# The last tile of the final LayerNorm: expert rows summed by TensorE with gate diagonals, and one store for the last expert

## The chip, the cores and the metric

The kernel runs on one core of one Trainium2 chip. The metric is the device time of one execution in microseconds (us). Before the change it was 561.96 us, the median of 3 runs (561.93 to 562.87).

## What is computed

One inference step of one layer: attention heads and gated short convolutions side by side, an output projection, a first LayerNorm, a mixture of 16 experts of which each token takes two, and a second LayerNorm. There are 640 tokens (128 context, 512 sample) of 1024 elements. The end of it, which the change touches, cut from the reference:

```python
def _layer_norm(x, g, b):
    xf = x.astype(jnp.float32)
    mu = jnp.mean(xf, axis=-1, keepdims=True)
    var = jnp.mean(jnp.square(xf - mu), axis=-1, keepdims=True)
    return ((xf - mu) * lax.rsqrt(var + LN_EPS)).astype(x.dtype) * g + b
...
    e_p, e_idx = lax.top_k(e_prob, TOP_K)
    w = g_p * e_p / jnp.sum(e_p, axis=-1, keepdims=True)
...
    act = jax.nn.silu(a) * up * gate[:, :, None]
    return jnp.einsum("nef,efd->nd", act, w_exp_out).reshape(shape)
...
        xs = _layer_norm(ALPHA * xs + gf * _hier_moe(xs * (1 + cf) + sf, *moe_params),
                         ln2_g[l], ln2_b[l])
```

## The kernel before

The five engines run programs of their own, written out by hand in the order in which their instructions stand, with semaphores between them. `PS` is the accumulator memory (PSUM), eight banks of 512 f32; `uni`, `raw`, `g`, `small` are tiles in SBUF.

**Experts.** For each of the 16 experts GpSimd gathers 128 token rows, TensorE multiplies them with the expert's two weight matrices, ScalarE copies the 128 result rows out of PSUM (`y_copy`, L1015), and GpSimd stores them with an indirect DMA into `y_dram` (named `expert_rows` in the trace) at a place that a list gives: each token has two rows there, one in each of two pages (`store_rows`, L676). The last expert's result is copied by ScalarE in two halves (`last_y_copy`, L1021 and L1023) and stored by GpSimd in two indirect DMAs of half rows (`store_last`, L681), with a list of its own, `list_last`, that VectorE works out early (L1570).

**Final LayerNorm.** SyncE waits until all stores have landed, then issues ten gathers of 512 KB (L593): for each of the five tiles of 128 tokens, in the order of `T_ORDER`, the tile's rows of the first page, `fin_y[:, n, 0, :]`, and of the second, `fin_y[:, n, 1, :]`. Per tile n the work is:

- ScalarE multiplies the first rows with their gate (`weight_rows`, L1105); VectorE adds the second rows times theirs (`add_rows`, L1706), multiplies with the modulation vector and sums along the row (`gate_rows`, L1713), and works out the negative mean (`mean`, L1719).
- TensorE adds the residual: `residual(n)` (L2269) puts ALPHA times x1 into banks 2n and 2n+1, for tiles 0 to 3 ahead of everything else; `gated(n)` (L2275) adds the gated rows by a multiplication with the identity. It can start once `gate_rows(n)` is through.
- ScalarE squares and sums (`squares`, L1125) and takes the root (`deviation`, L1132); VectorE takes the reciprocal (`inverse`, L1384) and writes the centred rows times the gain (`centred`, L1725); ScalarE scales them (`scaled_rows`, L1112), and GpSimd adds them to the output, which holds the shift already (L719).
- The last tile, n = 4, has no bank: VectorE adds its residual itself (`last_tile`, L1733 to L1739), and SyncE stores it in two halves (L597).

TensorE's order is `residual(0)` to `residual(3)`, then `gated(0)` to `gated(3)`. VectorE's order for n = 0 to 4 is `gate_rows(n)`, `mean(n)`, `add_rows(n+1)`, `inverse(n-1)`, `centred(n-1)`, and at the end the last tile. ScalarE's is three weightings, then for each n `squares(n)`, `deviation(n)`, `weight_rows(n+3)`, `scaled_rows(n-1)`. Ahead of all that VectorE multiplies x1 with the first LayerNorm's gain (L1746) and adds its shift (L1750), tile by tile; `residual(n)` waits for that.

Of the kernel before, what the change touches and what calls it, by code (L numbers as in the profile page):

```python
# [5 lines left out]
def build(nc, ins, outs):  # L6
# [5 lines left out]
    i32 = mybir.dt.int32  # L12
    ALU = mybir.AluOpType
    ACT = mybir.ActivationFunctionType
# [5 lines left out]
    D = ins["x_sample"].shape[2]  # L20
    TOK = NS + NP
    P = 128
    KD = D // P
    NT = TOK // P
# [14 lines left out]
    CH = 512  # L39
# [33 lines left out]
    with ctx:  # L73
# [3 lines left out]
        def sem(name):  # L77
            return ctx.enter_context(nc.semaphore(name))
# [39 lines left out]
        def dap(t, offset, pattern):  # L118
            return bass.AP(tensor=t.tensor, offset=offset, ap=pattern)
# [75 lines left out]
        sil = uni[:, 8192:8192 + 3 * DE].rearrange("p (b n) -> p b n", b=3)  # L195
        lists = cols[:, 32:32 + 2 * (NE + MORE)].bitcast(i32).rearrange("p (a e) -> p a e", a=2)
        list_s, list_d = lists[:, 0, :], lists[:, 1, :]
        list_last = cols[:, 84:86].bitcast(i32)
        list_t = cols[:, 86:86 + NE + MORE]
        slot_f = uni[:, 9510:9510 + 2 * NT]  # L200
        hgT_hi = act_hi[:, 0:2 * D].rearrange("p (b k t) -> p b k t", b=2, k=KD)
# [7 lines left out]
        fin_v = raw[:, 0, :].rearrange("p (a d) -> p a d", a=4)  # L209
        fin_y = uni[:, 0:NT * 2 * D].rearrange("p (n a d) -> p n a d", n=NT, a=2)  # L210
        alpha_id = uni[:, 11264:11264 + P]
        nmax = small[:, 68:84].rearrange("p (b n) -> p b n", b=2)
        rsum = small[:, 8:24].rearrange("p (b n) -> p b n", b=2)
        rinv = small[:, 84:100].rearrange("p (b n) -> p b n", b=2)
# [103 lines left out]
        s_zero = sem("zeros_ready")  # L318
        s_g0h = sem("first_rows_hi_half_ready")
        s_g0l = sem("first_rows_lo_half_ready")  # L320
        s_x1b = sem("x1_shift_loaded")
        s_o0 = sem("first_expert_one_hot_ready")
        s_h2t = sem("h2_transposed")
        s_h2c = sem("h2_T_ready")
# [44 lines left out]
        s_aid = sem("alpha_identity_ready")  # L369
        s_x1 = sem("x1_ready")  # L370
        s_xg = sem("x1_times_gain")
        s_x1g = sem("x1_gain_loaded")
        s_sq = sem("squares_summed")
        s_fz = sem("final_rows_with_residual")
        s_fu = sem("final_rows_times_gain")
# [51 lines left out]
        def cond_of(t):  # L427
            return 1 if t == NT - 1 else 0
# [9 lines left out]
        def _(sp):  # L438
# [138 lines left out]
            sp.dma_start(fin_v[:, 2, :], dap(ins["ln2_g"], 0, [[0, P], [1, D]])).then_inc(s_fv, 16)  # L577
            sp.wait_ge(s_hgt, NE - 1)
            sp.dma_start(x1_gain, dap(ins["ln1_g"], 0, [[0, P], [1, D]])).then_inc(s_x1g, 16)
            sp.dma_start(x1_shift, dap(ins["ln1_b"], 0, [[0, P], [1, D]])).then_inc(s_x1b, 16)  # L580
            sp.dma_start(fin_v[:, 3, :], dap(ins["ln2_b"], 0, [[0, P], [1, D]])).then_inc(s_fv, 16)
            sp.wait_ge(s_olo, NE)
            sp.wait_ge(s_slot, 1)
            sp.wait_ge(s_rows_all, 1)
            sp.wait_ge(s_yst[0], 16 * (NE // 2))
            sp.wait_ge(s_yst[1], 16 * (NE // 2 - 1))
            sp.wait_ge(s_yl, 32)
            for n, t in enumerate(T_ORDER):
                if n == 2:
                    sp.wait_ge(s_xg, NT)  # L590
# [14 lines left out]
        def _(pool):  # L605
# [70 lines left out]
                pool.indirect_dma_start(y_dram, bass.IndirectOffsetOnAxis(ap=list_d[:, c:c + 1], axis=0), y_sb[:, c % 2, :], None,  # L676
                                        bounds_check=2 * PAGE - 1, oob_is_err=False).then_inc(s_yst[c % 2], 16)

            def store_last(h):
                pool.wait_ge(s_ya, NE + h)  # L680
                pool.indirect_dma_start(y_dram.rearrange("r (h d) -> (r h) d", h=2),  # L681
                                        bass.IndirectOffsetOnAxis(ap=list_last[:, h:h + 1], axis=0),
                                        y_sb[:, 1, h * CH:(h + 1) * CH], None,
                                        bounds_check=4 * PAGE - 1, oob_is_err=False).then_inc(s_yl, 16)

            for c in range(1, NE + 4):
                if c < NE:
# [3 lines left out]
                        nc.gpsimd.memset(small[:, 102:103], 0.0).then_inc(s_gi, 1)  # L691
                if 4 <= c < NE + 3:
                    store_rows(c - 4)
            for h in range(2):
                store_last(h)
            more = overflow_chunks(pool)
            with pool.If(more > 0):
                pool.wait_ge(s_lc, 3)
# [24 lines left out]
        def _(act):  # L723
# [352 lines left out]
            with act.If(more > 0):  # L1076
                act.wait_ge(s_hot, 2)
                act.wait_ge(s_lt, 1)
                act.wait_ge(s_yl, 32)
                with act.Fori(0, more) as i:  # L1080

                    e = act.value_load(over_i[0:1, bass.ds(i + 1, 1)], min_val=0, max_val=NE - 1)
                    act.wait_ge(s_wlo, i + (E0 + NE))
                    act.wait_ge(s_wlp, i + NE)
                    act.wait_ge(s_olo, i + NE)
                    act.dma_start(raw_slot(1), we_in[e].rearrange("(p k) n -> p k n", p=P)).then_inc(s_ovw, 16)
                    act.dma_start(raw_o[:, 1, :].rearrange("p (k n) -> p k n", k=2),
                                  we_out[e].rearrange("(p k) n -> p k n", p=P)).then_inc(s_ovw, 16)
                    act.wait_ge(s_ovw, 32 * i + 32)
                    act.wait_ge(s_hid, i + NE)  # L1090
                    nc.scalar.activation(w_hi[:, 1, 0:4 * CH], raw[:, 1, 0:4 * CH], ACT.Copy).then_inc(s_whi, 1)
                    nc.scalar.activation(w_hi[:, 1, 4 * CH:8 * CH], raw[:, 1, 4 * CH:8 * CH], ACT.Copy).then_inc(s_whp, 1)
                    act.wait_ge(s_y, i + NE)
                    nc.scalar.activation(wo_hi, raw_o[:, 1, :].rearrange("p (k n) -> p k n", k=2), ACT.Copy).then_inc(s_ohi, 1)
                    gathered_hi(i + NE, 1)
                    half_tanh(i + NE, 1)
                    act_hi_copy(i + NE, 1)

                    act.wait_ge(s_y, i + (NE + 1))
                    nc.scalar.activation(y_sb[:, 1, :], PS[:, 6:8, :].rearrange("p a n -> p (a n)"), ACT.Copy).then_inc(s_ya, 1)  # L1100
# [32 lines left out]

            nc.scalar.activation(small[:, 92:93], eps, ACT.Sqrt)
            act.wait_ge(s_slot, 1)
            for n in range(3):
                weight_rows(n)
            for n in range(NT):
                if n == NT - 1:
                    scaled_rows(n - 1)  # L1140
                squares(n)
                deviation(n)
                if n + 3 < NT:
                    weight_rows(n + 3)
                if 1 <= n < NT - 1:
                    scaled_rows(n - 1)
# [3 lines left out]
        def _(dve):  # L1150
# [413 lines left out]
            for h in range(2):  # L1564
# [1 line left out]
                dve.wait_ge(s_g0h, h + 1)  # L1566
                V.tensor_tensor(hgT_lo[:, 0, ks, :], PS[:, h, :].rearrange("p (k t) -> p k t", k=4),
                                hgT_hi[:, 0, ks, :].bitcast(fp32), ALU.subtract).then_inc(s_g0l, 1)
            for h in range(2):
                V.tensor_scalar(list_last[:, h:h + 1], PS[:, 7, NE - 1:NE], 2.0, 2.0 * AWAY + h, ALU.mult, ALU.add)  # L1570
            V.tensor_scalar(list_d[:, 0:NE], PS[:, 7, 0:NE], AWAY, None, ALU.add).then_inc(s_lc, 1)
            dve.wait_ge(s_gi, 1)
            first_wlo_quarter(6).then_inc(s_wlp, 1)
# [134 lines left out]

            def gate_rows(n):

                dve.wait_ge(s_fs, n + 1)
                y1 = fin_y[:, n, 0, :]
                V.tensor_tensor_reduce(out=y1, in0=y1, in1=fin_v[:, cond_of(T_ORDER[n]), :], scale=1.0, scalar=0.0,  # L1713
                                       op0=ALU.mult, op1=ALU.add, accum_out=moe_sum[:, n:n + 1]).then_inc(s_fm, 1)

            def mean(n):
# [23 lines left out]
                                           op1=ALU.add).then_inc(s_finl, 1)  # L1740

            V.tensor_scalar(alpha_id, ident, ALPHA, None, ALU.mult).then_inc(s_aid, 1)
            dve.wait_ge(s_x1g, 16)
            dve.wait_ge(s_xn, NT)
            for t in T_ORDER:
                V.tensor_tensor(x1[:, t, :], x1[:, t, :], x1_gain, ALU.mult).then_inc(s_xg, 1)  # L1746
            dve.wait_ge(s_x1b, 16)
            dve.wait_ge(s_xg, NT)
            for n, t in enumerate(T_ORDER):
                V.tensor_tensor_reduce(out=x1[:, t, :], in0=x1[:, t, :], in1=x1_shift, scale=1.0, scalar=0.0, op0=ALU.add,  # L1750
# [5 lines left out]
            for n in range(NT + 1):  # L1756
                if n < NT:
                    gate_rows(n)
                    mean(n)
                if n + 1 < NT:  # L1760
                    add_rows(n + 1)
                if 1 <= n < NT:
                    inverse(NT + n - 1)
                    centred(n - 1)
# [4 lines left out]
        def _(pe):  # L1769
# [508 lines left out]
            pe.wait_ge(s_aid, 1)  # L2278
            for n in range(NT - 1):
                residual(n)  # L2280
            for n in range(NT - 1):
                gated(n)


def constants():
# [52 lines left out]
```

## Time and profile before

| | us |
|---|---|
| median of 3 runs | 561.96 (561.93 to 562.87) |
| profiled execution, its own time | 562.78 |
| its span | 560.9 |
| TensorE busy | 513.3 (92%) |
| VectorE busy | 442.5 (79%) |
| ScalarE busy | 272.8 (49%) |
| GpSimd busy | 103.1 (18%) |

The span runs from the first to the last recorded event on the core; the execution's own time has some 2 us around it. Busy time is counted by instruction, as a share of the span. In the profile's rows PE is TensorE's matmuls, PEld its weight loads, DVE is VectorE, ACT is ScalarE, POOL is GpSimd and SP is SyncE; times stand from the start of the span.

### The profile page before, as it was taken

To read this page: it belongs to the slowest core of one execution; us is meant where nothing else is said; L and a number is where in the kernel's file an instruction comes from. 1 tells how busy PE (TensorE), PEld (TensorE's weight loads), DVE (VectorE), ACT (ScalarE), POOL (GpSimd) and SP (SyncE) were. 2 spreads that over 40 slices of the span, in tenths; PEclk is the share of its full clock that TensorE was granted. 3 is DMA by queue.
4 is the path that set the end of the run, shared out by engine and by line. 5 is a ranking of instruction groups with operands and counts; after the bars stand their busy time and mean duration, and the time that the engine had idled before them with its cause. 6 is when DMAs were issued, how large, how long until landed. Compare 5 with 4: busy or idle time off the path is not lost.

```text
span 560.9 us, 8109 instructions
## 1 busy us (share of the span) xinstructions
PE 513.3 (92%) x3142; PEld 421.7 (75%) x3142; DVE 442.5 (79%) x720; ACT 272.8 (49%) x378; POOL 103.1 (18%) x114
## 2 busy tenths in 40 slices
PE   4999999999999997888999999999999999999670
PEld 1679999997899995666787787877888887777220
DVE  3216999989799406998559878979999988897895
ACT  2327502021221316887612215559888887784363
POOL 0005700012000001221000000213534242412301
PEclk9999999999999999999999999999999999999786
DMA  8997996629786622128099119649999999968567
GB/s 299 387 386 227 236 354 206 226 78 296 265 282 242 183 46 57 40 58 240 24 331 328 55 45 366 249 130 332 382 388 390 402 380 385 377 255 313 218 232 161
DMA packets 55743, 138.17 MB, mean 246 GB/s; under 512 B 8311, under 2 KB 17074, under 8 KB 49816
## 3 DMA queue, kind: packets, MB, share of 16 engines
q1 hardware_dynamic: 43704, 114.87, 57.8%
q0 software_dynamic: 9120, 20.80, 12.8%
q10 hardware_dynamic: 2880, 1.98, 1.2%
q8 instruction: 25, 0.41, 0.3%
q14 instruction: 14, 0.11, 0.1%
HBM read 127.61 MB, written 18.10 MB: 260 GB/s over the span
## 4 chain that ended last, share of the span: by engine, by line
PE 48%; DVE 25%; DMA 12%; issue 8%; ACT 5%; POOL 0%; DVEq 0%; SPq 0%; POOLq 0%; ACTq 0%
DMA uni<-in_w_expert_out 9%; PE PS L1872 7%; PE PS L1873 7%; PE PS L1877 7%; PE PS L1774 5%; PE PS L1776 5%; PE PS L1775 5%; DVE uni L1212 4%; DVE act_lo L1520 2%; PE PS L1801 2%; DMA raw<-in_w_ada 2%; PE PS L2269 2%; DVE PS L1322 1%; PE PS L1794 1%; ACT act_hi L991 1%
## 5 line engine op out<-in xcount | busy, mean ns | idle before, releaser
L1774 PE MATMUL PS<-w_hi,act_hi 128*128 128x512 f32 x256 | 103.6, 405 | 1.6 <-DVE act_lo L1541 0.9
L1776 PE MATMUL PS<-w_hi,act_lo 128*128 128x512 f32 x256 | 100.1, 391 | 0.0
L1775 PE MATMUL PS<-w_lo,act_hi 128*128 128x512 f32 x256 | 99.9, 390 | 0.0
L1872 PE MATMUL PS<-act_hi,w_hi 128*128 128x320 f32 x320 | 97.5, 313 | 0.2 <-issue 0.2
L1873 PE MATMUL PS<-act_lo,w_hi 128*128 128x320 f32 x320 | 96.4, 309 | 0.0
L1212 DVE SCALAR_TENSOR_TENSOR uni<-raw,uni 128x512 f32<-128x512 f32 x112 | 75.3, 747 | 1.3 <-DMA raw<-in_w_ada 1.3
L1877 PE MATMUL PS<-act_hi,w_lo 128*128 128x320 f32 x320 | 72.9, 309 | 0.0
L1448 DVE TENSOR_TENSOR w_lo<-raw,w_hi 128x2048 fp32r<-128x2048 f32 x28 | 64.0, 2285 | 1.0 <-ACT w_hi L981 0.7
L1872 PEld LDWEIGHTS PS<-act_hi,w_hi 128*128 128x128 f32 x320 | 60.1, 188 | 4.0 <-issue 2.8
L1873 PEld LDWEIGHTS PS<-act_lo,w_hi 128*128 128x128 f32 x320 | 60.1, 188 | 0.0
L1774 PEld LDWEIGHTS PS<-w_hi,act_hi 128*128 128x128 f32 x256 | 48.1, 188 | 13.6 <-issue 2.7
L981 ACT ACTIVATE w_hi<-raw 128x2048 fp32r<-128x2048 f32 x28 | 53.6, 1915 | 6.5 <-DMA raw<-in_w_expert_in 6.4
L1776 PEld LDWEIGHTS PS<-w_hi,act_lo 128*128 128x128 f32 x256 | 48.1, 188 | 10.5
L1775 PEld LDWEIGHTS PS<-w_lo,act_hi 128*128 128x128 f32 x256 | 48.2, 188 | 8.8
L736 ACT ACTIVATE w_hi<-raw 128x2048 fp32r<-128x2048 f32 x14 | 26.4, 1914 | 57.9 <-PE PS L1877 48.9
L1877 PEld LDWEIGHTS PS<-act_hi,w_lo 128*128 128x128 f32 x320 | 53.5, 188 | 0.0
L676 POOL DMA_INDIRECT expert_rows<-uni,cols x15 | 27.4, 1824 | 84.5 <-ACT uni L1015 84.5
L1520 DVE TENSOR_TENSOR act_lo<-uni,act_hi 128x2048 fp32r<-128x2048 f32 x14 | 32.1, 2293 | 6.9 <-ACT act_hi L991 6.9
L649 POOL DMA_DIRECT2D uni<-bias_windows x24 | 15.8, 665 | 115.3 <-DVE small L1322 114.9
L1178 DVE TENSOR_TENSOR w_lo<-raw,w_hi 128x2048 fp32r<-128x2048 f32 x14 | 31.6, 2286 | 5.3 <-ACT w_hi L736 5.3
L1322 DVE CUSTOM_DVE_ANT_1 PS<-PS,uni 128x512 f32<-128x512 f32 x32 | 21.5, 711 | 16.5 <-issue 15.7
L669 POOL DMA_INDIRECT uni<-h_rows,cols x15 | 26.3, 1753 | 32.9 <-PE PS L2177 17.1
(274 smaller groups left out, 874.6 us busy)
## 6 DMA issues: line engine op xcount, KB each, us to landing
raw<-in_w_expert_in SPq DMA_DIRECT2D x28, 1024.0 KB, 12.7
raw<-in_w_ada SPq DMA_DIRECT2D x20, 1024.0 KB, 7.4
uni<-in_w_expert_out SPq DMA_DIRECT2D x16, 1024.0 KB, 11.3
raw<-in_w_in SPq DMA_DIRECT2D x12, 1024.0 KB, 9.8
uni<-expert_rows SPq DMA_DIRECT2D x10, 512.0 KB, 7.3
uni<-in_w_ada SPq DMA_DIRECT2D x4, 1024.0 KB, 14.6
raw<-in_w_out SPq DMA_DIRECT2D x4, 1024.0 KB, 6.0
w_lo_before_subtraction<-in_w_expert_in SPq DMA_DIRECT2D x4, 1024.0 KB, 7.4
```

Of the source, the lines that this page charges most:

```text
L676: pool.indirect_dma_start(y_dram, bass.IndirectOffsetOnAxis(ap=list_d[:, c:c + 1], axis=0), y_sb[:, c % 2, :], None, bounds_check=2 * PAGE ...
L981: nc.scalar.activation(w_hi[:, b, half], loaded, ACT.Copy).then_inc((s_whi, s_whp)[h], 1)
L1178: V.tensor_tensor(w_lo[:, i % 2, half], raw[:, SLOT["w", i], half], w_hi[:, i % 2, half].bitcast(fp32), ALU.subtract).then_inc(s_wlo, 1)
L1212: V.scalar_tensor_tensor(out=acc, in0=w, scalar=cond[:, k, j:j + 1], in1=acc, op0=ALU.mult, op1=ALU.add).then_inc(s_adl, 1)
L1448: V.tensor_tensor(w_lo[:, b, half], loaded, w_hi[:, b, half].bitcast(fp32), ALU.subtract).then_inc((s_wlo, s_wlp)[h], 1)
L1520: V.tensor_tensor(ol, raw_o[:, b, :].rearrange("p (k n) -> p k n", k=2), oh.bitcast(fp32), ALU.subtract).then_inc(s_olo, 1)
L1774: T.matmul(out, lh, rh, start=first, stop=False)
L1775: T.matmul(out, lh, rl, start=False, stop=False)
L1776: return T.matmul(out, ll, rh, start=False, stop=last)
L1872: T.matmul(out, a, h_hi[:, k, sl], start=f, stop=False)
L1873: T.matmul(out, a, h_lo[:, k, sl], start=False, stop=False)
L1877: mm = T.matmul(out, b, h_hi[:, k, sl], start=False, stop=l)
```

## The change

Three things change, and the lists and semaphores that go with them.

- The last expert's 128 rows go out in one indirect store of whole rows, once both halves are copied; `list_last` goes.
- For the last tile (n = 4) ScalarE's `weight_rows(4)` and VectorE's `add_rows(4)` go. ScalarE builds two 128x128 matrices with the two gates of each token on their diagonal, `gate_diag`, ahead of its weightings. TensorE multiplies the last tile's first and second rows with them into banks 0 and 1 (`sum_last`), four matmuls between `gated(1)` and `gated(2)`. Banks 0 and 1 held tile 0, so `sum_last` waits for `centred(0)` (`s_fu`) and `squares(0)` (`s_sq`), for the diagonals, and for both of the last tile's gathers. `gate_rows(4)` reads PSUM.
- The loads of the first LayerNorm's gain and shift signal one semaphore, and VectorE waits for both ahead of the gain.

```diff
-            def store_last(h):
-                pool.wait_ge(s_ya, NE + h)
-                pool.indirect_dma_start(y_dram.rearrange("r (h d) -> (r h) d", h=2),
-                                        bass.IndirectOffsetOnAxis(ap=list_last[:, h:h + 1], axis=0),
-                                        y_sb[:, 1, h * CH:(h + 1) * CH], None,
-                                        bounds_check=4 * PAGE - 1, oob_is_err=False).then_inc(s_yl, 16)
+            def store_last():
+                pool.wait_ge(s_ya, NE + 1)
+                pool.indirect_dma_start(y_dram, bass.IndirectOffsetOnAxis(ap=list_d[:, NE - 1:NE], axis=0), y_sb[:, 1, :], None,
+                                        bounds_check=2 * PAGE - 1, oob_is_err=False).then_inc(s_yl, 16)
...
             act.wait_ge(s_slot, 1)
+            act.wait_ge(s_wlo, E0 + NE)
+            act.wait_ge(s_wlp, NE)
+            for c in range(2):
+                a = nc.scalar.activation(gate_diag[:, c, :], ident, ACT.Copy, scale=gates[:, c, NT - 1:NT])
+            a.then_inc(s_last_sum, 1)
...
-                if n + 3 < NT:
+                if n + 3 < NT - 1:
                     weight_rows(n + 3)
...
-            for h in range(2):
-                V.tensor_scalar(list_last[:, h:h + 1], PS[:, 7, NE - 1:NE], 2.0, 2.0 * AWAY + h, ALU.mult, ALU.add)
...
             def gate_rows(n):
 
-                dve.wait_ge(s_fs, n + 1)
                 y1 = fin_y[:, n, 0, :]
-                V.tensor_tensor_reduce(out=y1, in0=y1, in1=fin_v[:, cond_of(T_ORDER[n]), :], scale=1.0, scalar=0.0,
+                if n < NT - 1:
+                    dve.wait_ge(s_fs, n + 1)
+                    rows_sum = y1
+                else:
+                    dve.wait_ge(s_last_sum, 2)
+                    rows_sum = PS[:, 0:2, :].rearrange("p a n -> p (a n)")
+                V.tensor_tensor_reduce(out=y1, in0=rows_sum, in1=fin_v[:, cond_of(T_ORDER[n]), :], scale=1.0, scalar=0.0,
                                        op0=ALU.mult, op1=ALU.add, accum_out=moe_sum[:, n:n + 1]).then_inc(s_fm, 1)
...
-            dve.wait_ge(s_x1g, 16)
+            dve.wait_ge(s_x1g, 32)
...
-                if n + 1 < NT:
+                if n + 1 < NT - 1:
                     add_rows(n + 1)
...
-            for n in range(NT - 1):
-                gated(n)
+            def sum_last():
+
+                n = NT - 1
+                pe.wait_ge(s_fu, 1)
+                pe.wait_ge(s_sq, 1)
+                pe.wait_ge(s_last_sum, 1)
+                pe.wait_ge(s_fy[n], 16)
+                pe.wait_ge(s_fy2[n], 16)
+                for h in range(2):
+                    for c in range(2):
+                        mm = T.matmul(PS[:, h, :], gate_diag[:, c, :], fin_y[:, n, c, h * CH:(h + 1) * CH], start=c == 0, stop=c == 1)
+                mm.then_inc(s_last_sum, 1)
+
+            gated(0)
+            gated(1)
+            sum_last()
+            gated(2)
+            gated(3)
```

TensorE's last instructions before the change (`g` holds x1, `uni` the gathered rows, `const` the identity), with what each waits for:

```order
2165 L2275 MATMUL PS<-uni,const 128x512 [waits rows_gated]
2166 L2275 MATMUL PS<-uni,const 128x512
2167 L2275 MATMUL PS<-uni,const 128x512 [waits rows_gated]
2168 L2275 MATMUL PS<-uni,const 128x512
2169 L2275 MATMUL PS<-uni,const 128x512 [waits rows_gated]
2170 L2275 MATMUL PS<-uni,const 128x512
2171 L2275 MATMUL PS<-uni,const 128x512 [waits rows_gated]
2172 L2275 MATMUL PS<-uni,const 128x512
```

The same place with the change:

```order
2167 L2279 MATMUL PS<-uni,const 128x512 [waits rows_gated]
2168 L2279 MATMUL PS<-uni,const 128x512
2169 L2295 MATMUL PS<-uni,raw 128x512 [waits final_rows_gathered_4,gate_diagonals_and_last_sum_ready,second_rows_gathered_4,squares_summed,final_rows_times_gain]
2170 L2295 MATMUL PS<-uni,raw 128x512 x3
2171 L2279 MATMUL PS<-uni,const 128x512 [waits rows_gated]
2172 L2279 MATMUL PS<-uni,const 128x512
2173 L2279 MATMUL PS<-uni,const 128x512 [waits rows_gated]
2174 L2279 MATMUL PS<-uni,const 128x512
```

The four matmuls of the sum (`raw` holds the diagonals) stand ahead of the gated products of tiles 2 and 3, which keep their own waits.

VectorE before the change, from the gate of tile 3 to the gate of tile 4:

```order
627 L1713 ISA uni,small<-uni,raw 128x1024 [waits rows_summed]
628 L1713 ISA small 128x1
629 L1719 SCALAR_TENSOR_TENSOR small<-small 128x1 [waits rows_gated]
630 L1706 SCALAR_TENSOR_TENSOR uni<-uni,gates 128x1024 [waits second_rows_gathered_4,first_rows_weighted]
631 L1384 RECIPROCAL small<-small 128x1 [waits std_ready]
632 L1725 SCALAR_TENSOR_TENSOR uni<-PS,small,raw 128x1024 [waits vector_chain]
633 L1713 ISA uni,small<-uni,raw 128x1024 [waits rows_summed]
```

And with the change:

```order
626 L1718 ISA uni,small<-uni,raw 128x1024 [waits rows_summed]
627 L1718 ISA small 128x1
628 L1724 SCALAR_TENSOR_TENSOR small<-small 128x1 [waits rows_gated]
629 L1386 RECIPROCAL small<-small 128x1 [waits std_ready]
630 L1730 SCALAR_TENSOR_TENSOR uni<-PS,small,raw 128x1024 [waits vector_chain]
631 L1718 ISA uni,small<-PS,raw 128x1024 [waits gate_diagonals_and_last_sum_ready]
```

The add of the last tile is gone, and the reciprocal of tile 2 follows the mean of tile 3; the last gate takes its input from PSUM.

## Rows read from the trace of the kernel before

**Rows 1.** Chain of waits in order of time: start us, us, engine, tile, line.
```profile
524.54 9.95 PE PS L2269 x16
...
538.07 1.28 DVE uni L1725
...
540.55 3.66 PE PS L2275 x4
...
544.29 1.21 ACT uni L1125 x2
```

**Rows 2.** Busy time by stretch; behind the engines: PEclk, DMA share, GB/s.
```profile
537.10:540.50 3.40, 0.83 (x2) 0.00 (x0) 2.99 (x5) 3.33 (x8) 0.00 (x0) 1.00 0.85 333
540.50:543.90 3.40, 3.35 (x4) 1.18 (x4) 3.33 (x5) 1.88 (x2) 0.93 (x1) 0.50 0.00 1
543.90:547.30 3.40, 2.28 (x5) 0.68 (x4) 3.30 (x7) 2.97 (x5) 0.21 (x2) 1.00 0.87 131
```

**Rows 3.** Timeline, TensorE: start us, us, engine, line, operation, [idle before <-releaser].
```profile
534.33 0.19 PEld L2275 LDWEIGHTS PS<-uni,const 128*128 128x128 f32 x1 [0.24 <-issue]
534.33 3.60 PE L2275 MATMUL PS<-uni,const 128*128 128x512 f32 x8
534.76 0.19 PEld L2275 LDWEIGHTS PS<-uni,const 128*128 128x128 f32 x1 [0.24 <-issue]
...
541.57 0.34 PEld L2275 LDWEIGHTS PS<-uni,const 128*128 128x128 f32 x1 [0.52 <-issue]
542.42 0.34 PEld L2275 LDWEIGHTS PS<-uni,const 128*128 128x128 f32 x1 [0.52 <-issue]
```

**Rows 4.** Timeline, VectorE.
```profile
537.87 0.16 DVE L1384 RECIPROCAL small<-small 128x1 f32<-128x1 f32 x1 [0.37 <-ACT small L1132]
...
544.54 1.28 DVE L1706 SCALAR_TENSOR_TENSOR uni<-uni,gates 128x1024 f32<-128x1024 f32 x1
545.86 0.17 DVE L1384 RECIPROCAL small<-small 128x1 f32<-128x1 f32 x1
```

**Rows 5.** Gathers: timeline of first and tenth issue; tenth, ninth, eighth, us to landing.
```profile
525.56 0.33 SPq L593 DMA_DIRECT2D uni<-expert_rows  x1
530.00 0.45 SPq L593 DMA_DIRECT2D uni<-expert_rows  x1
...
uni<-expert_rows SPq DMA_DIRECT2D x1, 512.0 KB, 11.4
uni<-expert_rows SPq DMA_DIRECT2D x1, 512.0 KB, 9.9
uni<-expert_rows SPq DMA_DIRECT2D x1, 512.0 KB, 9.1
```

**Rows 6.** Last stores: timeline, ScalarE and GpSimd; us to landing, whole rows, half rows.
```profile
515.83 1.02 ACT L1015 ACTIVATE uni<-PS 128x1024 f32<-128x1024 f32 x1
517.62 1.69 POOL L676 DMA_INDIRECT expert_rows<-uni,cols  x1 [6.88 <-ACT uni L1015]
519.49 0.60 ACT L1023 ACTIVATE uni<-PS 128x512 f32<-128x512 f32 x1 [0.70 <-PE PS L1776]
521.90 1.97 POOL L681 DMA_INDIRECT expert_rows<-uni,cols  x1 [0.30 <-issue]
...
expert_rows<-uni,cols POOLq DMA_INDIRECT x1, 3.9
expert_rows<-uni,cols POOLq DMA_INDIRECT x1, 3.6
```

**Rows 7.** What covers the rest: timeline, SyncE, VectorE, ScalarE; shift's us to landing.
```profile
508.65 0.52 SPq L580 DMA_DIRECT2D uni<-in_ln_b  x1
...
517.26 5.76 DVE L1746 TENSOR_TENSOR g<-g,uni 128x1024 f32<-128x1024 f32 x5
...
529.13 1.15 ACT L1105 ACTIVATE uni<-uni,gates 128x1024 f32<-128x1024 f32 x1 [6.98 <-DMA uni<-expert_rows]
...
uni<-in_ln_b SPq DMA_DIRECT2D x1, 512.0 KB, 8.0
```

More of the change, by code:

```diff
@@ L197, in build @@
         list_s, list_d = lists[:, 0, :], lists[:, 1, :]
-        list_last = cols[:, 84:86].bitcast(i32)
         list_t = cols[:, 86:86 + NE + MORE]
@@ L211, in build @@
         alpha_id = uni[:, 11264:11264 + P]
+        gate_diag = raw[:, 1, 0:2 * P].rearrange("p (c t) -> p c t", c=2)
         nmax = small[:, 68:84].rearrange("p (b n) -> p b n", b=2)
@@ L320, in build @@
         s_g0l = sem("first_rows_lo_half_ready")
-        s_x1b = sem("x1_shift_loaded")
+        s_last_sum = sem("gate_diagonals_and_last_sum_ready")
         s_o0 = sem("first_expert_one_hot_ready")
@@ L371, in build @@
         s_xg = sem("x1_times_gain")
-        s_x1g = sem("x1_gain_loaded")
+        s_x1g = sem("x1_gain_and_shift_loaded")
         s_sq = sem("squares_summed")
@@ L579, in _ @@
             sp.dma_start(x1_gain, dap(ins["ln1_g"], 0, [[0, P], [1, D]])).then_inc(s_x1g, 16)
-            sp.dma_start(x1_shift, dap(ins["ln1_b"], 0, [[0, P], [1, D]])).then_inc(s_x1b, 16)
+            sp.dma_start(x1_shift, dap(ins["ln1_b"], 0, [[0, P], [1, D]])).then_inc(s_x1g, 16)
             sp.dma_start(fin_v[:, 3, :], dap(ins["ln2_b"], 0, [[0, P], [1, D]])).then_inc(s_fv, 16)
@@ L586, in _ @@
             sp.wait_ge(s_yst[1], 16 * (NE // 2 - 1))
-            sp.wait_ge(s_yl, 32)
+            sp.wait_ge(s_yl, 16)
             for n, t in enumerate(T_ORDER):
@@ L693, in _ @@
                     store_rows(c - 4)
-            for h in range(2):
-                store_last(h)
+            store_last()
             more = overflow_chunks(pool)
@@ L1078, in _ @@
                 act.wait_ge(s_lt, 1)
-                act.wait_ge(s_yl, 32)
+                act.wait_ge(s_yl, 16)
                 with act.Fori(0, more) as i:
@@ L1568, in _ @@
                                 hgT_hi[:, 0, ks, :].bitcast(fp32), ALU.subtract).then_inc(s_g0l, 1)
-            for h in range(2):
-                V.tensor_scalar(list_last[:, h:h + 1], PS[:, 7, NE - 1:NE], 2.0, 2.0 * AWAY + h, ALU.mult, ALU.add)
             V.tensor_scalar(list_d[:, 0:NE], PS[:, 7, 0:NE], AWAY, None, ALU.add).then_inc(s_lc, 1)
@@ L1746, in _ @@
                 V.tensor_tensor(x1[:, t, :], x1[:, t, :], x1_gain, ALU.mult).then_inc(s_xg, 1)
-            dve.wait_ge(s_x1b, 16)
             dve.wait_ge(s_xg, NT)
```

## The prediction

> **What bounds the kernel now.** The profiled execution took 562.78 us in all, 0.82 above the median of the runs, 561.96. Since the change touches the final LayerNorm and the store ahead of it, I read four views of the last 45 us, in this order.
>
> First the chain of waits, in order of time [rows 1]. From 524.54 it runs through TensorE: the residual products (L2269, 16 records), the gated products of tile 0 (L2275), ScalarE's squares, VectorE's `centred`, and again TensorE: the gated products of tile 2, 540.55 to 544.21. ScalarE squares them at 544.29, and the chain goes on through VectorE to the last store. No landing of the gathered rows is in it. Each f32 matmul of 128x512 leaves two records, so a tile's two gated matmuls are four of them.
>
> Second, the granted clock [rows 2]: 1.00 (2.4 GHz) until 540.5, 0.50 (1.2 GHz) from 540.5 to 543.9, then 1.00. TensorE's records ended at 534.33 + 3.60 = 537.93 [rows 3], and it had idled until 540.55 before it fell. Weight loads, one per record, show what that costs: 0.43 us from one to the next at the high level (534.33 to 534.76), 0.85 at the low one (541.57 to 542.42) [rows 3].
>
> Third, VectorE [rows 4]. Its weighted adds look like work that bounds, but the reciprocal of tile 2 (545.86) needs ScalarE's squares of tile 2 (544.29 to 545.50 [rows 1]) and the deviation after them, 0.3 us; the add of the last tile, 544.54 to 545.82, fills exactly that wait. VectorE loses nothing by it now. The reciprocal of tile 0, at 537.87, had likewise waited 0.37 us for ScalarE, so VectorE had time to spare ahead of that point too.
>
> Fourth, the transfers [rows 5]: the ten 512 KB gathers are issued from 525.56 on; the tenth, the last tile's second half of its pair, at 530.00, lands 11.4 us later, at 541.4. Its reader, the add at 544.54, has 3 us of slack.
>
> **The change, part by part.**
>
> *One store in place of two.* GpSimd started the store of the 15th expert 0.77 us after ScalarE's copy ended (515.83 + 1.02 = 516.85, then 517.62) [rows 6]. The single store waits for the second half's copy, which ends at 519.49 + 0.60 = 520.09, so it starts at 520.86. Whole rows took 3.9 us from issue to landing, half rows 3.6 [rows 6]: it lands at 524.76, where the second half store landed at 521.90 + 3.6 = 525.50. SyncE's gathers start 0.74 us sooner, at 524.8. This is worth nothing by itself: tile 0's sum, gate and TensorE's residuals cover it, since TensorE begins the gated products of tile 0 only when the residual records are through, and those hang on VectorE's additions, not on the stores. The gathers' last landing moves to 541.4 - 0.74 = 540.65. The bounds: 541.4, if the one store is as slow as the two, and 539.9, if the tenth gather comes without its tail: from the eighth to the ninth the time to landing rose by 0.8 us (9.1 to 9.9), to the tenth by 1.5 [rows 5]. I take 540.65, since the same gathers follow in the same order. The Trainium skill ("DMA: Bandwidth & Descriptors", section "Anatomy of one DMA — SWDGE (gpsimd) path") fits a GpSimd DMA by 2.0 us plus bytes over 436 GB/s; an estimate by it puts 0.6 us between 512 and 256 KB where the rows show 0.3, and the rows are used.
>
> *The add and the weighting of the last tile go.* On VectorE 1.28 us at 544.54, on ScalarE 1.15 us. By the third view the reciprocal behind that add waits for tile 2's squares in any case, so the removal gives 0 unless those squares come sooner; at most it gives 1.2.
>
> *The gate diagonals.* Two ScalarE instructions of 128x128, which the trace does not show. Below, nothing; above, two times the 0.60 of a 128x512 copy [rows 6]. ScalarE is idle for 6.98 us before its first weighting at 529.13 [rows 7], so they cost 0. Without that cover they would cost up to 1.2.
>
> *The two small list instructions* stand ahead of an idle wait of VectorE and go unnoticed: 0. *The joined semaphore:* VectorE's multiplications by the gain now wait for the shift as well. It was issued at 508.65 and landed 8.0 later, at 516.65; the multiplications began at 517.26 [rows 7]. Cover 0.6 us, cost 0. Were it gone, everything would move by the delay, as the residuals follow from these.
>
> *Reading the sum from PSUM.* The gate of the last tile reads PSUM. `centred` reads PSUM in 1.28 us, the add reads SBUF in 1.28 [rows 1, 4]: 0; above, 0.07 if its other kind of instruction differs.
>
> *Four matmuls ahead of tile 2's gated ones.* This is the term that decides. Their eight records stand between `gated(1)` and `gated(2)` on TensorE, in program order, and behind their waits stand the gated products of tiles 2 and 3. They wait for `centred(0)`, which ends at 538.07 + 1.28 = 539.35 [rows 1], for the squares of tile 0 and for both of the last tile's landings, 540.65. The landing comes last. Before, `gated(2)` could start at 540.55 on its own input. Now TensorE idles from 537.9 to 540.7, at least as long as before, so I take the same fall of the clock: low until 543.95. Then eight records of the sum and four of `gated(2)` are to be run: in 540.7 to 543.95, 3.25 / 0.855 = 3.8 records; the other 8.2 at 0.43 take 3.53; with 0.15 for the last one's end that is 547.63. ScalarE squares tile 2 at 547.65 in place of 544.29: +3.36. What follows is the old chain, one after the other: reciprocal at 549.2, `centred(2)`, the last gate, `centred(3)`, the last tile. TensorE has tile 3 ready 1.7 us after tile 2, ScalarE has its deviation by 551.5, in time for 551.9. So the whole +3.36 arrives at the end, and no saved add sets off any of it, for it was wait.
>
> The Trainium skill ("TensorE: Matmul & The Clock Gate", section "What's actually happening") says that "the default state is throttled, and activity releases the throttle". If the eight records in the old idle stretch counted so, the clock would stay up; that is the second case below. By the rows, though, they can only begin at the end of that stretch.
>
> **Sum.** 562.78 + 3.4 = 566.2 as a profiled execution; less 0.82, 565.4 against the median of 561.96.
>
> **The rivals.**
>
> *The clock stays up.* For it: TensorE works until 537.9 at the high level. Against it: it fell after 2.62 us of idleness, and now there are 2.8. Then 12 records at 0.43 from 540.7 end at 546.0, so +1.65 to 1.75: 563.6.
>
> *It stays up and the last rows land without their tail.* Start at 539.9, 5.16 + 0.15 later 545.2, squares at 545.25: +0.9, 562.85, within the 0.2% (1.1 us) that a measurement of this kernel can tell from no change.
>
> *Faster.* The sum runs in TensorE's gap and VectorE really loses its add. The place is the end of `gated(2)`: before 544.25 the kernel wins, after it the kernel loses; at 543.0 the full 1.2 us are won, 560.75. For it: VectorE is busy nearly without a break, and TensorE has a gap of 2.6 us. Against it: even at the high clock 12 records take 5.3 us, so the sum would have to start by 538.9, ahead of `centred(0)`'s end, or its records would have to follow each other faster than 0.43. It needs landings, squares and `centred(0)` all earlier by over a microsecond than the profile has them.
>
> *It does not do what it says:* the sum might wait for nothing new if the landing were early. That is the case above, with 539.4 as its limit.
>
> **How the numbers follow.** The forecast 0.58; clock up 0.22; clock up and no tail 0.12; faster 0.08. The predicted time is the likeliest case's, 565.4. Upwards, the clock can fall or come back later than in this one profile: four more records at the low level add 4 x 0.43 = 1.7, so its own range is 564.2 to 567.3. Downwards the range takes in both clock-up cases, to 562.7. Faster 0.08, same 0.12, slower 0.80.
>
> **What would show it.** In the profile of the changed kernel: one indirect store at about 520.9; gathers from 524.8; the sum's records starting at 540.6 to 540.8, waiting for the gathered rows and not for `centred(0)`; the clock at 0.50 under them; squares of tile 2 near 547.6; and VectorE idle for some 4 us between the mean of tile 3 (544.5) and the reciprocal of tile 2. If the sum starts at 539.4, the landing was overrated; if squares(2) stand before 544.3, the whole argument is wrong.

## The result and the profile after

The changed kernel took 567.0 us, the median of 6 runs (565.27 to 567.64), where the kernel before took 562.78 (561.93 to 564.45, 6 runs) beside it: a ratio of 1.0064, 95% interval 1.0049 to 1.0080, so slower: by 4.2 us between the medians, by 3.6 us by the ratio. In a later set of runs the ratio was 1.0082 (1.0058 to 1.0105). Its profiled execution took 565.27 us with a span of 563.4, the quickest of the six; it answers to the 562.78 us and 560.9 of before.

Chain of waits of the changed kernel, in order of time (start us, us, engine, tile, line); it answers to [rows 1]:

```profile
529.83 11.20 DMA uni<-expert_rows
...
541.17 3.67 PE PS L2295 x8
544.84 1.73 PE PS L2279 x4
...
546.65 1.21 ACT uni L1122 x2
...
548.22 0.17 DVE small L1386
548.42 1.28 DVE uni L1730
```

The landing of the tenth gather, absent from the chain before, now stands in it with 11.20 us. Behind it come the eight records of the sum and the four of tile 2's gated products (4 of L2279), and ScalarE's squares of tile 2 at 546.65, where they stood at 544.29 [rows 1]: 2.36 us later, and the span is 2.5 us longer.

Timeline of the same kernel, GpSimd's store, SyncE's gathers, ScalarE's diagonals, TensorE and VectorE:

```profile
520.92 1.96 POOL L681 DMA_INDIRECT expert_rows<-uni,cols  x1 [1.44 <-ACT uni L1020]
521.91 0.68 ACT L1136 ACTIVATE raw<-const,gates 128x128 f32<-128x128 f32 x2
...
525.18 5.18 SPq L593 DMA_DIRECT2D uni<-expert_rows  x10
...
541.17 3.67 PE L2295 MATMUL PS<-uni,raw 128*128 128x512 f32 x8 [3.04 <-DMA uni<-expert_rows]
...
548.22 0.17 DVE L1386 RECIPROCAL small<-small 128x1 f32<-128x1 f32 x1 [4.07 <-ACT small L1129]
...
549.62 1.21 DVE L1718 CUSTOM_DVE_ANT_0 uni<-PS,raw 128x1024 f32<-128x1024 f32 x1
```

The single store starts at 520.92 and the gathers at 525.18, 0.38 us sooner than before [rows 5]. The two diagonals take 0.68 us together in ScalarE's idle stretch. TensorE waits 3.04 us for the gathered rows; VectorE has no add at 544 [rows 4] and waits 4.07 us at the reciprocal of tile 2.

Busy time by stretch in that execution: TensorE's gap, the sum, the gated products of tiles 2 and 3 (behind the engines: PEclk, DMA share, GB/s); it answers to [rows 2]:

```profile
538.10:541.10 3.00, 0.02 (x1) 0.00 (x0) 2.96 (x5) 2.75 (x5) 0.00 (x0) 1.00 0.56 228
541.10:544.70 3.60, 3.53 (x9) 1.65 (x10) 2.98 (x6) 0.00 (x0) 0.98 (x1) 1.00 0.45 46
544.70:548.30 3.60, 3.57 (x9) 1.31 (x7) 0.08 (x1) 1.61 (x4) 0.00 (x0) 1.00 0.51 100
```

After 3.04 us of idleness TensorE started the sum at the high level, which [rows 2] had not shown after 2.62 us. The median's loss, 4.2 us, is larger than the profile's 2.5; the last experiment shows part of the difference, the clock under the sum.

### The profile page after: what moved, and what is told of

Same layout as the page of the kernel before. It is cut to its first block, busy times and chain, and to the rows that moved or that the text cites. A ratio compares the mean times of both kernels' runs of the same rounds, so it can differ in the third digit from the quotient of the medians.

```text
span 563.4 us, 8120 instructions
## 1 busy us (share of the span) xinstructions
PE 514.3 (91%) x3149; PEld 422.3 (75%) x3150; DVE 440.7 (78%) x717; ACT 272.4 (48%) x379; POOL 103.1 (18%) x113
## 3 DMA queue, kind: packets, MB, share of 16 engines
q10 hardware_dynamic: 2880, 1.98, 1.1%
## 4 chain that ended last, share of the span: by engine, by line
PE 44%; DVE 24%; DMA 17%; issue 8%; ACT 5%; SPq 1%; POOL 0%; DVEq 0%; POOLq 0%; ACTq 0%
DMA uni<-in_w_expert_out 11%; PE PS L1876 8%; PE PS L1877 8%; PE PS L1881 7%; PE PS L1778 4%; DVE w_lo L1450 4%; PE PS L1780 4%; PE PS L1779 4%; DVE act_lo L1522 4%; DMA uni<-in_w_ada 2%; DMA uni<-expert_rows 2%; DVE PS L1324 1%; ACT act_hi L988 1%; DVE uni L1336 1%; PE PS L1798 1%
## 5 line engine op out<-in xcount | busy, mean ns | idle before, releaser
L669 POOL DMA_INDIRECT uni<-h_rows,cols x15 | 27.8, 1856 | 32.1 <-PE PS L2181 15.9
```

Source lines behind the costliest of these rows:

```text
L669: pool.indirect_dma_start(hg[:, b, :], None, h2_dram, bass.IndirectOffsetOnAxis(ap=col, axis=0), bounds_check=TOK - 1, oob_is_err=False).t ...
```

## The experiments

All were timed in 5 rounds beside the kernel before. Ratios are to that kernel, with their 95% interval. Since the program ahead of the final LayerNorm takes a different time in each profile, I compare stretches inside a profile: from the start of `centred(0)` to the start of the last pair of VectorE instructions, 538.07 to 553.15 before, 15.08 us; 537.60 to 555.51 in the changed kernel, 17.91.

### The store alone, and the sum alone

The store alone is this part of the change, with its function, its list and its counts, without the rest:

```diff
-            for h in range(2):
-                store_last(h)
+            store_last()
```

> The kernel before with the one indirect store alone (no sum on TensorE, no joined semaphore). Theory P (the loss comes from where the sum of the last tile stands on TensorE): the store moves the gathers up by 0.3 to 0.7 us, nothing waits for them, so the time is that of the kernel before within 0.4 us, and squares of tile 2 stay at 544.3. Rival S (the single store costs something, as its 4.2 us to landing against 3.6 might say): slower by 0.3 us or more, with the gathers issued no sooner than 525.6.

562.49 us, ratio 0.9980 (0.9958 to 1.0001): no change that can be told from none, and none of the loss. From the start of the second half's copy to the first gather it took 5.50 us (521.58 to 527.08), 6.07 before (519.49 to 525.56). Rival S falls. The stretch was 14.96 us.

The sum alone is the changed kernel with the two half-row stores.

> The changed kernel with the two half-row stores of before put back. Theory P: the gathers start some 0.4 us later than with the one store, so the sum starts at about 541.5 and the loss against the kernel before is 0.4 us more than the changed kernel's 4.2 (median) or 2.5 (profile): 3.0 to 4.8 us. Rival S: it is clearly faster than the changed kernel, the loss under 2 us.

567.78 us, ratio 1.0066 (1.0040 to 1.0092), 3.7 us, in the range of theory P. In its profile the sum began at 542.02, behind 3.88 us of waiting for the gathered rows, with the clock partly low (0.51 in the mean from 542.0 to 545.5): its eight records took 5.37 us, and the stretch 20.44. The whole loss belongs to the sum.

```profile
542.02 5.37 PE L2301 MATMUL PS<-uni,raw 128*128 128x512 f32 x8 [3.88 <-DMA uni<-expert_rows]
```

### The same matmuls without the landing

```diff
-                pe.wait_ge(s_fy[n], 16)
-                pe.wait_ge(s_fy2[n], 16)
...
-                        mm = T.matmul(PS[:, h, :], gate_diag[:, c, :], fin_y[:, n, c, h * CH:(h + 1) * CH], start=c == 0, stop=c == 1)
+                        mm = T.matmul(PS[:, h, :], gate_diag[:, c, :], x1[:, T_ORDER[c], h * CH:(h + 1) * CH], start=c == 0, stop=c == 1)
```

> The changed kernel, its four matmuls of the sum at the same place but fed from x1, which is long there, in place of the gathered rows; they wait only for the centred rows and the squares of tile 0 and for the diagonals. The last tile's expert rows are left out of the result. Theory P: the sum starts at 539.0, its eight records end at 542.4, the gated products of tile 2 at 544.1, so squares of tile 2 stand at 544.2 and the time is that of before within 0.5 us: the whole loss was the wait for the landing (2.2 us) and the clock that falls in it. Rival M (the matmuls themselves, the PSUM read or the order on ScalarE cost it): still 1.7 us or more slower.

The two waits for the gathers stand ahead of the last gate on VectorE instead.

563.73 us, ratio 0.9997 (0.9977 to 1.0016): the loss is gone. The profiled execution was the quickest of its twelve (561.0). Timeline of TensorE, ScalarE and VectorE:

```profile
535.91 1.28 DVE L1732 SCALAR_TENSOR_TENSOR uni<-PS,small,raw 128x1024 f32<-128x1024 f32 x1
...
537.25 3.70 PE L2295 MATMUL PS<-g,raw 128*128 128x512 f32 x8 [0.82 <-DVE uni L1732]
...
542.76 1.11 ACT L1122 ACTIVATE uni<-PS,small 128x1024 f32<-128x1024 f32 x1 [3.58 <-PE PS L2281]
...
544.33 0.16 DVE L1386 RECIPROCAL small<-small 128x1 f32<-128x1 f32 x1 [1.87 <-ACT small L1129]
```

The eight records start right behind `centred(0)` (535.91 + 1.28 = 537.19) and take 3.70 us. VectorE still waits 1.87 us at the reciprocal of tile 2, 0.6 more than the add that left took, and the stretch is 15.71 us against 15.08. Rival M falls: in this profile the matmuls, the read of PSUM and the diagonals cost those 0.6 us, and the wait for the landing, with the clock in it, cost the rest.

### The sum behind tile 2's gated products

```diff
-            sum_last()
             gated(2)
+            sum_last()
             gated(3)
```

> The changed kernel with the sum behind the gated products of tile 2 in place of ahead of them. Theory P: squares of tile 2 no longer wait for the landing and stand at 542.4 (clock at the high level) to 544.3 (low); now the gated products of tile 3 stand behind the sum, end at 547.5 to 549.5, and the reciprocal of tile 3 waits for them: 0.5 to 2.5 us slower than before, and 1.5 us or more faster than the changed kernel. Rival M: no faster than the changed kernel.

566.15 us, ratio 1.0035 (1.0014 to 1.0057), 2.0 us slower. VectorE's timeline:

```profile
544.32 0.16 DVE L1386 RECIPROCAL small<-small 128x1 f32<-128x1 f32 x1
...
549.42 0.16 DVE L1386 RECIPROCAL small<-small 128x1 f32<-128x1 f32 x1 [2.21 <-ACT small L1129]
```

At tile 2 it does not wait any more; at tile 3 it waits 2.21 us. The sum followed tile 2's gated products without a wait for the landing (542.15, where their last record was ending, 540.33 + 1.98), so its records alone delay what stands behind them; the stretch was 16.14 us. Its ratio of 1.0035 lies below the changed kernel's 1.0064 and 1.0082, but its interval overlaps the first one (1.0049 to 1.0080) and ends at the second (1.0058 to 1.0105); timed beside it in the same set, the kernel with the sum alone took 1.6 us more by the medians (567.78). So the place in TensorE's order is part of the cause by the profile, its share of the time is likely and not shown, and no place behind it is free either.

### TensorE kept busy in the gap

```diff
                 pe.wait_ge(s_last_sum, 1)
+                for _ in range(3):
+                    T.matmul(PS[:, 0, 0:512 - P], ident, const[:, 0:512 - P], start=True, stop=True)
                 pe.wait_ge(s_fy[n], 16)
```

> The changed kernel with three matmuls of the identity, 128x384, into bank 0 between the wait for tile 0's centred rows and the wait for the last tile's landing: TensorE works from 539.0 on and waits for the landing hardly at all. Theory P: the clock no longer falls in the gap, so every run is like the changed kernel's profiled one: squares of tile 2 at 546.6, and against the kernel before 1.5 to 2.9 us slower, where the changed kernel's median was 4.2. Rival N (the clock has no part; the profiled execution was quick by chance): as slow as the changed kernel, 3.5 to 4.5 us.

565.82 us, ratio 1.0045 (1.0033 to 1.0058), 2.3 us. The fill's six records ran from 540.09, the sum from 542.13 in 3.61 us at the high level, and the stretch was 17.66 us, as in the changed kernel's profile (17.91). That fits theory P in its range. Its interval overlaps the changed kernel's first one (1.0049 to 1.0080) and just touches the second (1.0058 to 1.0105), so the gain over it is likely and not shown; the clock's own share is read from the last experiment's profile.

### The add taken away

Two conditions in the kernel before, `if n + 3 < NT` and `if n + 1 < NT`, with `NT - 1`, and the last gate waiting for the gathers:

```diff
-                if n + 1 < NT:
+                if n + 1 < NT - 1:
                     add_rows(n + 1)
```

> The kernel before without the weighting and the add of the last tile: its two gates and its second rows are left out of the result. Theory P: where the clock is low under tile 2's gated products, the reciprocal of tile 2 waits for ScalarE as before, and the removal gives 0; where it is high, the full 1.2 us. So the profile shows VectorE idle ahead of that reciprocal by 1.2 us at the low clock, by nearly 0 at the high one; the median is 0 to 1.2 us faster than before. Rival V (VectorE's work bounds this stage in any case): 1.2 us faster also where the clock is low.

564.08 us, ratio 1.0007 (0.9990 to 1.0023): nothing gained. Timeline of TensorE, ScalarE and VectorE:

```profile
540.70 3.63 PE L2279 MATMUL PS<-uni,const 128*128 128x512 f32 x4 [2.47 <-DVE small L1717]
...
544.42 1.11 ACT L1125 ACTIVATE uni<-PS,small 128x1024 f32<-128x1024 f32 x1 [2.94 <-PE PS L2279]
...
545.99 0.16 DVE L1384 RECIPROCAL small<-small 128x1 f32<-128x1 f32 x1 [1.22 <-ACT small L1132]
```

The clock was low under tile 2's gated products (four records in 3.63 us), and where the add stood VectorE waited 1.22 us for ScalarE. The removed work was wait. Rival V falls. Theory P's other half, 1.2 us won where the clock is high, this profile cannot show, and the median shows no trace of it. The profile of a later kernel bears on it: the kernel before with only the last tile's residual moved (below). Timeline of TensorE, VectorE and ScalarE there:

```profile
539.59 1.98 PE L2282 MATMUL PS<-uni,const 128*128 128x512 f32 x4 [2.33 <-DVE small L1713]
...
543.58 1.28 DVE L1706 SCALAR_TENSOR_TENSOR uni<-uni,gates 128x1024 f32<-128x1024 f32 x1
544.78 0.15 DVE L1384 RECIPROCAL small<-small 128x1 f32<-128x1 f32 x1
...
547.37 0.29 ACT L1132 ACTIVATE small<-small 128x1 f32<-128x1 f32 x1
```

The four records took 1.98 us at the high level, and the reciprocal of tile 2 waited for nothing but the add. Yet the deviation of tile 3 ended only at 547.66, and none of what leads to it (the gate of tile 3, TensorE, ScalarE) stands behind the add, while the mean of tile 4 ended at 547.59. An estimate from these rows: without the add the same wait would have come at the reciprocal of tile 3, and nothing would have been won, or 0.3 us if tile 3's records too had taken 1.98 us in place of 2.51. By it the add filled a wait at either clock, which theory P had not said.

### The last tile's rows ahead of tile 3's

```diff
+            GATHERS = [(m, T_ORDER[m]) for m in (0, 1, 2, 4, 3)]
...
+                n, t = GATHERS[n]
```

> The changed kernel with the last tile's rows gathered ahead of tile 3's. Theory P: they land at 538.5, the sum starts at 539.0 and ends at 542.4, tile 2's squares stand at 544.2 as before; tile 3's rows land at 541.1, so its add starts 1.0 us late on VectorE, ahead of a wait: against the kernel before -0.3 to +1.0 us, and 2 us or more faster than the changed kernel. Rival M (the matmuls or the PSUM read cost it): as slow as the changed kernel.

563.26 us, ratio 0.9997 (0.9983 to 1.0012). This computes the whole result, keeps the sum where the change put it, and has no loss: the sum started at 542.03, 0.06 us behind the end of `centred(0)` (540.69 + 1.28), and the add of tile 3 waited 1.08 us for its rows, as expected. The stretch was 16.18 us in the profile, 1.1 more than before, which is that wait; it was the longest of the twelve executions (566.11). Timeline of TensorE and VectorE:

```profile
540.69 1.28 DVE L1732 SCALAR_TENSOR_TENSOR uni<-PS,small,raw 128x1024 f32<-128x1024 f32 x1
...
542.03 3.70 PE L2297 MATMUL PS<-uni,raw 128*128 128x512 f32 x8 [0.84 <-DVE uni L1732]
...
544.38 1.29 DVE L1708 SCALAR_TENSOR_TENSOR uni<-uni,gates 128x1024 f32<-128x1024 f32 x1 [1.08 <-DMA uni<-expert_rows]
```

### The sum in two halves

```diff
             gated(1)
-            sum_last()
+            sum_last(0)
             gated(2)
+            sum_last(1)
             gated(3)
```

The gathers follow each other as rows of tiles 0 to 2, first rows of tile 3, left halves of the last tile's two, second rows of tile 3, right halves.

> The sum in two halves of four records, one ahead of tile 2's gated products, one behind them, and the last tile's rows gathered in column halves: the left halves between tile 3's first and second rows, the right halves last. Theory P: the left half of the sum starts at 539.0, ends at 540.7, the gated products of tile 2 end at 542.5, the right half of the sum at 544.3, tile 3's gated products at 546.1; TensorE has no gap in which the clock falls, VectorE waits nowhere after the reciprocal of tile 0, and the removed add is won in full: 0.8 to 1.3 us faster than before. Rival M: no faster than the kernel before.

562.62 us, ratio 0.9983 (0.9967 to 0.9998). VectorE's timeline:

```profile
543.06 0.16 DVE L1402 RECIPROCAL small<-small 128x1 f32<-128x1 f32 x1
...
546.79 0.16 DVE L1402 RECIPROCAL small<-small 128x1 f32<-128x1 f32 x1 [0.92 <-ACT small L1145]
...
551.16 0.16 DVE L1402 RECIPROCAL small<-small 128x1 f32<-128x1 f32 x1 [0.43 <-ACT small L1145]
```

From the sum's left half to tile 3's gated products TensorE had no gap, and the longest ahead of it was 0.83 us; the reciprocal of tile 2 followed 0.13 us behind the mean of tile 3. But the one of tile 3 waited 0.92 us, which the expectation denied: gate of tile 3, gated products, squares, deviation, one after the other, end later than `centred(2)` and the last gate do. The stretch was 14.99 us, 0.09 less than before: of the add's 1.2 us hardly any was won. Once more, on another chip:

> The split kernel once more, on whatever chip comes, since its gain is small beside the spread of the runs. Theory P: 0.4 to 1.6 us faster than the kernel before, with the left half of the sum on TensorE right behind tile 0's centred rows and the right half behind tile 2's gated products. Rival C (its first result was chance): within 0.3 us of the kernel before or slower.

562.37 us, ratio 0.9991 (0.9978 to 1.0004), with 0.91 us of wait at the same place and a stretch of 15.00. Both theories keep a share here: the order stands as planned, the gain is not told from none. By the medians it is 0.9 us in both sets, ten times what the stretch shows, and the split kernel has the single store too, which by itself gave a ratio of 0.9980. Where the 0.9 us lie, and whether they are the sum's, the store's or chance, is open.

### The last tile's residual moved ahead

The waits of 0.92 and 0.43 us asked to be filled. In the split kernel, and by itself in the kernel before:

```diff
+                if n == NT - 1:
+                    last_residual()
                 if 1 <= n < NT:
                     inverse(NT + n - 1)
                     centred(n - 1)
...
-                if n == NT - 1:
-                    scaled_rows(n - 1)
                 squares(n)
                 deviation(n)
+                if n == NT - 1:
+                    scaled_rows(n - 1)
```

> The split kernel, with the last tile's residual (128x1024, 1.2 us on VectorE) moved ahead of the reciprocal of tile 3, and its squares ahead of the last scaling on ScalarE. In the split kernel VectorE waited 0.92 us at that reciprocal and 0.43 at the last one. Theory P: both waits are filled, the last two instructions of VectorE start 1.3 us sooner than in the split kernel, 1.3 to 3.0 us faster than the kernel before. Rival F (the waits stand for a chain over TensorE and ScalarE that simply moves to the next place): no more than 0.5 us faster than the split kernel's 0.9.

> The same move in the kernel before, with no sum on TensorE. Theory P: VectorE does not wait at the reciprocal of tile 3 there, as the last tile's add fills that time, so only the 0.43 us ahead of the last reciprocal can be won: 0 to 0.6 us faster. Rival F: as much as in the split kernel, over 1 us.

564.96 us, ratio 1.0033 (1.0015 to 1.0050), and 564.17 us, 1.0018 (0.9999 to 1.0038): both expectations missed, the second by little beside its interval. The bound of rival F held, though not for its reason, since the waits were filled. VectorE did win: the stretches were 13.47 us (538.05 to 551.52) and 14.43 (537.11 to 551.54), 1.6 and 0.6 shorter than before. The end did not follow: from there to the end of the span it took 11.58 and 8.96 us, 7.75 before. SyncE's waits in the last 13 us of the first of the two:

```profile
SPq L613 <- DVE uni L1765: 20.7, 2, 20.4
SPq L616 <- DMA out_y_sample<-uni: 6.7, 1, 6.7
```

and in the last 11 us of the kernel before:

```profile
SPq L597 <- DVE uni L1739: 23.8, 2, 23.5
SPq L600 <- DMA out_y_sample<-uni: 2.9, 1, 2.9
...
SPq L601 <- DMA out_y_sample<-uni: 1.3, 1, 1.3
```

The scaling of tile 3 went behind the last squares, so GpSimd's accumulating store of tile 3 was issued at 552.29, together with SyncE's last stores (552.30), where it had 2.4 us ahead of them before; it took 7.7 us to land in place of 6.3, and SyncE waited 6.7 us for the stores in place of 2.9 and then 1.3. The end is set by the store there. Whether the 7.7 us come from the stores' meeting, and what fills the time from the landing, 560.0, to the end of the span, 563.1, no run shows.

### The changed kernel with the clock down

> The changed kernel once more, beside the same runs of the kernel before as the two above. Theory P: 2.5 to 4.5 us slower; if its profiled execution has the clock at the low level under the sum this time, the sum's eight records take 5 to 7 us in place of 3.7 and squares of tile 2 stand at 548 to 550. Rival N (the clock has no part in the sum's stretch): the eight records take 3.7 us again, whatever the clock did.

567.45 us, ratio 1.0082 (1.0058 to 1.0105). Timeline of TensorE and VectorE, and behind it the busy time by stretch around the sum:

```profile
542.24 5.13 PE L2295 MATMUL PS<-uni,raw 128*128 128x512 f32 x8 [3.23 <-DMA uni<-expert_rows]
...
550.74 0.16 DVE L1386 RECIPROCAL small<-small 128x1 f32<-128x1 f32 x1 [5.04 <-ACT small L1129]
...
552.14 1.21 DVE L1718 CUSTOM_DVE_ANT_0 uni<-PS,raw 128x1024 f32<-128x1024 f32 x1
```

```profile
539.00:542.20 3.20, 0.01 (x1) 0.00 (x0) 3.13 (x6) 3.17 (x5) 0.00 (x0) 0.93 0.51 204
542.20:545.60 3.40, 3.36 (x5) 1.61 (x6) 3.33 (x6) 0.22 (x1) 0.98 (x1) 0.56 0.28 35
545.60:549.00 3.40, 3.40 (x10) 1.49 (x9) 0.10 (x1) 0.00 (x0) 0.00 (x0) 1.00 0.66 119
```

This execution had what the first lacked: TensorE came from 3.23 us of idleness, the clock under the sum was 0.56 in the mean, its eight records took 5.13 us in place of 3.67, and the wait at the reciprocal of tile 2 was 5.04 us, 0.97 more than the 4.07. The execution took 567.34 us, 2.07 more than the first, and its stretch was 18.88 us, 0.97 more. Rival N falls for the sum's stretch. The remaining 1.1 us of those 2.07 lie outside that stretch: `centred(0)` started 1.55 us later (539.15 here, 537.60 there), and the end of the span followed the last pair 0.42 us sooner. Of the 1.55 us, 0.70 are the sixteen residual records, 10.11 us here and 9.41 there; the clock under them was still 0.50 from 529 to 531 here, and 0.88 and 1.00 there.

## Why the prediction was right, and where it was not

It said 565.4 us against a median of 561.96, 3.4 us slower; by the medians, 4.2 us were measured in the first set and 3.7 in the second. The time itself, 567.0, lies 1.6 us above the forecast and 0.3 inside its upper bound; half of the 1.6 is the kernel before, whose median is 562.78 over six runs. The direction, the place and the mechanism held; some of its sizes, and the limit that it gave to the opposite case, did not.

- **One store.** Start 520.86 was forecast, 520.92 measured. The landing took 4.2 us in place of 3.9, so the gathers came 0.38 us sooner and not 0.74. Worth nothing by itself, as forecast: the store alone gave a ratio of 0.9980, whose interval reaches 1.0001.
- **The last landing.** 540.65 was forecast; the sum began at 541.17. This term was 0.4 us too small (541.03 in the chain), which is the store's share; the tenth gather took 11.2 us, nearly the 11.4 of before.
- **The sum ahead of `gated(2)`.** VectorE idle for some 4 us ahead of the reciprocal of tile 2: 4.07 and 5.04 measured. Without the landing the loss vanished (0.9997), and so it did with the rows gathered sooner (0.9997), with intervals that end at 1.0016 and 1.0012, below 1.0049, where the changed kernel's begins; with the sum behind `gated(2)` the wait left tile 2 for tile 3, and the ratio was 1.0035. That is the cause, shown by two kernels and borne out by the third. The sum's records cost something without any landing as well: 0.6 us in the stretch of the first of these, whose expectation had put the whole loss down to the landing and the clock.
- **The clock.** The forecast let it fall as before. In the profiled execution it did not, so that one is the case "the clock stays up", for which 1.65 to 1.75 us were given and 2.5 measured; 0.5 us of that is the sum's start, 541.17 in place of 540.7. In two other profiles it was low for part of the sum, and there the eight records took 5.13 and 5.37 us, where the forecast's own terms give an estimate of 5.2 (3.25, 4.2 x 0.43 and 0.15). Which of the two the median sees, no single profile could tell; the gap filled with matmuls measured 2.3 us. The step "the same fall of the clock" was thus right for some executions and wrong for the one that the first profile shows. The forecast took the fall from a single profile and gave the other case 0.22; how often each comes no run counted, so how much of the size's nearness to the median is luck is open.
- **The removed add.** 0 forecast; 1.0007 (0.9990 to 1.0023) without it. The forecast's upper value, 1.2 us if tile 2's squares come sooner, is answered in the last point.
- **The diagonals and the read of PSUM.** 0.68 us in the idle stretch; the last gate read PSUM in 1.21 us against 1.22 from SBUF. The Trainium skill ("VectorE: DVE Perf Modes", section "The TRN2 errata — SBUF-src ops pay a fixed extra latency per instruction") gives VectorE a larger fixed cost from PSUM than from SBUF, 120 cycles against 58; these rows show no such difference.
- **"At 543.0 the full 1.2 us are won."** This step, in the case of "faster", failed. With `gated(2)` in time (its end 5.03 us behind the start of `centred(0)`, 543.0 being 4.93) the split kernel's VectorE stretch was only 0.09 us shorter, since the add had also covered the chain that leads to the reciprocal of tile 3.

## What to carry to other kernels

Before work is moved off a busy engine, look at what the next instruction there waits for: an add that fills such a wait is free, and taking it away only shows the wait, there or one tile later. Work moved to an idle engine enters that engine's program order, and all of its inputs, the slowest transfer among them, become inputs of what stands behind it; put it where its last input has landed, or land that input sooner. When the end of the last compute stage is pulled in, check whether the last store still has its lead.

## What the runs showed of the hardware that I had not expected

- TensorE's clock after a gap differs from one execution to the next: 0.50 after 2.62 us of idleness before the change, 1.00 after 3.04 us with it, and partly 0.50 again (0.56 in the mean) after 3.23 us in the second profile of the same kernel. The Trainium skill ("TensorE: Matmul & The Clock Gate", section "What's actually happening") ties the clock to how busy the engine has been recently; these three gaps alone do not order the outcomes.
- The last indirect store of whole rows took 4.2 us to land in the changed kernel (4.1 in its second profile), and the one of the expert ahead of it, of the same size, 4.0 and 3.9 there and 3.9 before the change. By the fit of the Trainium skill ("DMA: Bandwidth & Descriptors", section "Anatomy of one DMA — SWDGE (gpsimd) path"), 2.0 us plus bytes over 436 GB/s, 512 KB would be an estimated 3.2 us; all of these landings took longer.
